# A hybrid attention, retention and mixture-of-experts layer on one core: smaller first transfers, and one gather moved ahead of the bias products

## The chip, the cores and the metric

The kernel runs on 1 core of one Trainium2 chip. The metric is the device time of one execution in microseconds (us), as a median of several runs. Before the change it is 1058.08 us, the median of 3 runs that lie between 1056.56 and 1059.06 us.

## The reference

One layer over 272 tokens (16 meta tokens and 256 frames; 48 pad slots in front of them are masked), width 1024, everything in float32:

```python
xn   = rms_norm(h, norm_mix_g)
proj = xn @ w_in                       # 512 q, 128 k, 128 v, and 4 x 512 for retention
attn = window attention with sinks, ALiBi, QK-norm (8 heads, 2 kv heads)
ret  = chunkwise retention (4 heads of 128), group norm, * silu(gate)
h    = h + [attn | ret] @ w_out
xf   = rms_norm(h, norm_ffn_g)
top 4 of 32 experts per token, softmax over the 4 logits -> combine[t, e]
for e in range(32):
    gu = xf @ w_gate_up[e] + b_gate_up[e]              # 1024 x 2048
    y  = ((clip(up) + 1) * gate * sigmoid(1.702 * gate)) @ w_down[e] + b_down[e]
    h += combine[:, e] * y
```

All 32 experts' weights are read, whatever the router chooses: 32 x (8 + 4) MB.

## The kernel before

The whole kernel is written by hand for the five engines, with semaphores; the order in each engine's program is the order of the work.

**The start.** The transposed input `xT` (128 partitions, 8 blocks of 272 columns, one block for each 128 of the 1024 input features; such a block is called a k step here) is loaded in four parts of two k steps. In front of the first part lie 8 columns with the gain of the norm. VectorE multiplies each part by the gain (L835) and increments `xg_gain`. The first 768 columns of `w_in` (512 query columns, then 256 key and value columns) are loaded in 8 transfers of one k step each. The two hardware queues share these loads: SyncE's queue issues the weights of k step 0 (L456) and then `xT` parts 1, 2 and 3 (L459), ScalarE's queue issues `xT` part 0 (L639) and then the weights of k steps 1 to 7 (L641). SyncE then waits for the weights of k step 3 and issues the plain `x` for the norm's sums of squares (L461 to L464) and the rest of `w_in` in 1 MB chunks (L452).

**TensorE at the start.** It multiplies ones by ones 8 times (L1361), which gives no result that is used. Then `keys_values(k)` (L1368) and `queries(k)` (L1373) run in the order kv 0, kv 1, q 0, kv 2, kv 3, q 1, kv 4, kv 5, q 2, kv 6, kv 7, then the meta tokens (L1235) and q 3 to q 7. `keys_values(k)` waits for the gain and for the weights `kv_part[k]`. `queries` has no wait of its own. A float32 product shows as two matmul records in the trace.

**The mixer.** Projections of the retention (L1267, L1264, L1227), attention and retention follow, then `w_out` (L1477) and the router. The rest of the `w_in` chunks and `w_out` go through the slots of one buffer, the ring. TensorE gives slots back with `chunk_used`.

**The experts.** The ring holds 10 slots of 2 MB. SyncE waits until TensorE has released a slot (`chunk_used`, and for the first ones `ret_ps`, `pv_ps` or `mix_ready`; the waits are at L513 to L516 in `wait_mixer`) and then issues the next expert weights (L486 for 4 MB, L491 for 2 MB, L500, L503 and L508 for `w_down`). For each expert TensorE gathers the 64 chosen tokens by a product with a selection matrix (L1600 for the first expert, L1593 in `gather` for the others), adds the bias by a small bfloat16 product (L1560 in `add_bias`, which waits until VectorE has read the banks 0 and 1 of the expert before: `gu_read`, L1115 and L1116), multiplies by gate and up weights (L1625, 8 k steps, a slot is released after every second one) and by the down weights (L1644).

`expert_step(n, ...)` works ahead: it computes gate and up of expert n + 1 and the down product of expert n, and it gathers half of the tokens' features for a later expert (`gather_part`). The first call (`early`: group 0, u = 0) runs `add_bias`, k steps 0 and 1, then `gather_part`, then k steps 2 to 7. All other calls run `gather_part` first.

**The end.** `last_step` multiplies by the last rows as they land. ScalarE copies one half of the last result to `y[0]` (L775, semaphore `y_sb`), VectorE the other half to `y[1]` (L1167, semaphore `y_last`). TensorE waits for both, and then spreads the result over the tokens: two products with `y[0]`, two with `y[1]` (L1766, L1767). VectorE adds them to `h` (L1192) and four stores follow.

Of the kernel before, what the change touches and what calls it, by code (L numbers as in the profile page):

```python
# [23 lines left out]
ALU = mybir.AluOpType  # L24
# [5 lines left out]
KT = D // P  # L30
# [39 lines left out]
PRE = len(IN_CHUNKS) + 4  # L70
START = 3
RING_ORDER = (2, 3, 6, 7, 4, 5, 8, 9, 0, 1)

# [149 lines left out]
def build(nc, a):  # L223
    ctx = ExitStack()
    with ctx:
# [3 lines left out]
        def sem(name):  # L229
            return ctx.enter_context(nc.semaphore(name))  # L230
# [109 lines left out]
        def col(n):  # L340
# [14 lines left out]
            sem(f"loaded_{n}") for n in ("x", "table", "mixer_table", "bias", "bdown"))  # L355
        ld_xT, kv_part = [sem(f"loaded_xT{j}") for j in range(4)], [sem(f"kv_q_weights{k}") for k in range(KT)]
        stored = sem("stored")
# [55 lines left out]
        def start_weights(k):  # L413

            return ring[:, k * 768:(k + 1) * 768]
# [30 lines left out]
        def _(sp):  # L446
# [8 lines left out]
            w_kv = a["w_in"][0].rearrange("(k p) n -> p k n", p=P)  # L455
            sp.dma_start(start_weights(0), w_kv[:, 0, 0:768]).then_inc(kv_part[0], 16)  # L456
            for j in range(1, 4):
                cs = slice(KT + 2 * j * KEYS, KT + (2 * j + 2) * KEYS)
                sp.dma_start(xT_room[:, cs], a["xT"][:, cs]).then_inc(ld_xT[j], 16)  # L459
# [175 lines left out]
        def _(act):  # L635
            S = nc.scalar
            w_kv = a["w_in"][0].rearrange("(k p) n -> p k n", p=P)
            cs = slice(0, KT + 2 * KEYS)
            act.dma_start(xT_room[:, cs], a["xT"][:, cs]).then_inc(ld_xT[0], 16)  # L639
            for k in range(1, KT):  # L640
# [167 lines left out]
        def _(dve):  # L808
# [18 lines left out]
            def spread_cols(ap, n, w):  # L827

                return ap.unsqueeze(2).broadcast_to([ap.shape[0], n, w])

            V.memset(y[0], 0.0).then_inc(y_zero, 1)

            for k in range(0, KT, 2):
                dve.wait_ge(ld_xT[k // 2], 16)
                V.tensor_tensor(xT[:, k:k + 2, :], xT[:, k:k + 2, :], spread_cols(gain[:, k:k + 2], 2, KEYS), ALU.mult).then_inc(xg_gain, 1)  # L835
            dve.wait_ge(ld_x, 16 * 6)
# [361 lines left out]
        def _(pe):  # L1198
# [160 lines left out]
            pe.wait_ge(ones_set, 1)  # L1359
            for i in range(8):  # L1360
                T.matmul(bank[6][:, 0:P], ones[:], ones[:], start=True, stop=True)  # L1361
            def keys_values(k):

                if k % 2 == 0:
                    pe.wait_ge(xg_gain, k // 2 + 1)
                pe.wait_ge(kv_part[k], 16)
                for t in range(NT):
                    T.matmul(bank[t][:, 0:256], xT[:, k, tok(t)], start_weights(k)[:, 512:768], start=(k == 0), stop=(k == KT - 1))  # L1368

            def queries(k):  # L1370

                for t in range(NT):
                    ins = T.matmul(bank[2 + t][:], tok_q(xT[:, k, :], t), start_weights(k)[:, 0:512], start=(k == 0), stop=(k == KT - 1))  # L1373
                return ins
# [284 lines left out]
            def expert_step(n, m, g, r, u, end=0):  # L1659
# [23 lines left out]
                rows = slice(CAP if lead else 0, P)  # L1683
                if end < 2 and not early:
                    gather_part()
# [4 lines left out]
                for k in range(KT):  # L1690
                    if early and k == 2:
                        gather_part()
                    if k == 2 and end == 2:
# [43 lines left out]
            with pe.Fori(0, limit) as r:  # L1737
# [25 lines left out]
                pe.wait_ge(y_sb, r * E + (E + 1))  # L1763
                pe.wait_ge(y_last, r + 1)
                for j in range(2):
                    T.matmul(bank[6 + j][:], selT[:, 0, :], y[j], start=True, stop=True).then_inc(last_ps, 1)  # L1766
                    T.matmul(bank[(2, 4)[j]][:], selT[:, 1, :], y[j], start=True, stop=True).then_inc(last_ps, 1)  # L1767
# [31 lines left out]
```

## Time and profile before

| | |
|---|---|
| Median of 3 runs | 1058.08 us (1056.56 to 1059.06) |
| The profiled execution | 1059.45 us |
| Its span, first to last instruction | 1057.5 us |
| TensorE busy (PE) | 996.2 us, 94% |
| VectorE (DVE), ScalarE (ACT), GpSimd (POOL) busy | 242.0, 123.0, 32.3 us |
| Moved by DMA | 425.55 MB, mean 402 GB/s |
| Share of q1 (SyncE's queue) in the time of the 16 DMA engines | 94.5% |
| Share of q10 (ScalarE's queue) | 0.7% |

Busy time is the sum over one engine's instructions; the engines run beside each other, so a busy engine need not be the one that sets the end. The profile also gives the chain of work that ended last, followed back from the last instruction through whatever released each step. In a timeline row the first number is the start, the second how long the merged group took, and what stands in brackets at the end is how long the engine had been idle and who ended it.

### The profile page before, as it was taken

The numbers are of one execution on the slowest core, as the hardware profiler recorded it, in microseconds if no ns is written. First come the engines' busy times: TensorE is split into PE (matmuls) and PEld (weight loads), VectorE is DVE, ScalarE is ACT, GpSimd is POOL, SyncE is SP. The second block draws the span as 40 slices with busy tenths as digits, with TensorE's granted clock in tenths as the row PEclk, the third lists the DMA queues.
The fourth block names the chain that finished last, engine by engine and source line by source line (L and its number), as shares of the span: only waits on it lengthen the run. The fifth ranks groups of instructions, "written<-read, shape, count | busy, mean of one in ns | idle before, by whom it ended". The sixth has DMA issues, their size and how long they took to land.

```text
span 1057.5 us, 11529 instructions
## 1 busy us (share of the span) xinstructions
PE 996.2 (94%) x4709; PEld 415.3 (39%) x4709; DVE 242.0 (23%) x568; ACT 123.0 (12%) x239; POOL 32.3 (3%) x32
## 2 busy tenths in 40 slices
PE   9999999999999999989989898999999898989998
PEld 6765454333333333333333233333333332333332
DVE  2442542221212121212121121112121211211222
ACT  2132131110101010100101010000001010100011
POOL 0710100000000000000000000000000000000000
PEclk9999999999999999999999999999999999999999
DMA  9923799999999999999999999999999999999996
GB/s 328 382 99 159 320 365 392 426 428 427 429 434 430 431 433 431 429 429 434 431 431 431 433 433 430 433 431 433 431 431 433 433 430 433 433 430 427 427 426 270
DMA packets 26782, 425.55 MB, mean 402 GB/s; under 512 B 2656, under 2 KB 2656, under 8 KB 11040
## 3 DMA queue, kind: packets, MB, share of 16 engines
q1 hardware_dynamic: 25552, 422.02, 94.5%
q10 hardware_dynamic: 1200, 3.10, 0.7%
q8 instruction: 22, 0.36, 0.1%
q14 instruction: 8, 0.07, 0.0%
HBM read 424.06 MB, written 1.05 MB: 402 GB/s over the span
## 4 chain that ended last, share of the span: by engine, by line
PE 60%; DMA 38%; DVE 0%; issue 0%; SPq 0%; DVEq 0%
DMA ring<-in_w_down 35%; PE bank L1625 24%; PE bank L1644 12%; PE bank L1605 4%; PE bank L1593 4%; DMA ring<-in_w_gate_up 3%; PE bank L1227 3%; PE bank L1477 3%; PE bank L1267 1%; PE bank L1373 1%; PE bank L1264 1%; PE bank L1560 1%; PE bank L1637 1%; PE bank L1368 1%; PE bank L1284 1%; PE bank L1274 0%
## 5 line engine op out<-in xcount | busy, mean ns | idle before, releaser
L1625 PE MATMUL bank<-ring,xT 128*64 128x512 f32 x2048 | 456.9, 598 | 19.0 <-DMA ring<-in_w_gate_up 18.4
L1625 PEld LDWEIGHTS bank<-ring,xT 128*64 128x64 f32 x2048 | 142.9, 137 | 291.2 <-issue 259.0
L1644 PE MATMUL bank<-ring,xT 128*64 128x512 f32 x992 | 224.3, 605 | 34.3 <-DMA ring<-in_w_down 34.3
L1644 PEld LDWEIGHTS bank<-ring,xT 128*64 128x64 f32 x992 | 70.4, 139 | 185.1 <-issue 131.5
L1115 DVE TENSOR_SCALAR area<-bank 128x512 f32<-128x512 f32 x32 | 22.1, 692 | 331.9 <-PE bank L1625 331.9
L1129 DVE TENSOR_TENSOR h<-h,bank 128x512 f32<-128x512 f32 x64 | 41.1, 684 | 149.1 <-PE bank L1605 147.2
L1083 DVE TENSOR_TENSOR xT<-bank,table 128x512 f32<-128x512 f32 x30 | 20.7, 691 | 211.2 <-PE bank L1593 211.2
L1593 PEld LDWEIGHTS bank<-area,xr 128*128 128x128 f32 x480 | 55.8, 191 | 24.3 <-issue 24.3
L1593 PE MATMUL bank<-area,xr 128*128 128x128 f32 x480 | 61.6, 281 | 0.0
L764 ACT COPY xT<-bank 128x512 f32<-128x512 f32 x31 | 18.1, 585 | 307.4 <-PE bank L1637 307.4
L760 ACT ACTIVATE area<-area 128x512 f32<-128x512 f32 x32 | 20.2, 630 | 248.1 <-DVE area L1115 248.1
L769 ACT COPY area<-bank 64x512 f32<-64x512 f32 x31 | 17.9, 578 | 212.5 <-PE bank L1644 212.5
L1605 PE MATMUL bank<-area 128*128 128x512 f32 (+1 forms) x64 | 33.1, 598 | 0.0
L1605 PE MATMUL bank<-late,area 128*128 128x512 f32 (+1 forms) x64 | 32.7, 592 | 0.0
L1227 PE MATMUL bank<-ring,xT 128*128 128x512 f32 x64 | 30.0, 596 | 0.0
L1477 PE MATMUL bank<-ring,xT 128*128 128x512 f32 x64 | 28.9, 594 | 0.0
L1637 PEld LDWEIGHTS bank<-table,area 128*128 128x128 f32 x128 | 17.8, 208 | 26.0 <-issue 26.0
L1637 PE MATMUL bank<-table,area 128*128 128x128 f32 x128 | 23.9, 309 | 0.0
L1560 PE MATMUL bank<-bias,area 96*64 96x512 bf16 x132 | 21.2, 399 | 1.5 <-DVE area L1116 1.5
L1119 DVE SCALAR_TENSOR_TENSOR area<-area 128x512 f32<-128x512 f32 x32 | 22.2, 692 | 1.1
L1122 DVE TENSOR_TENSOR area<-area 128x512 f32<-128x512 f32 x32 | 22.1, 692 | 1.1
L1116 DVE TENSOR_SCALAR area<-bank 128x512 f32<-128x512 f32 x32 | 21.8, 680 | 0.0
(211 smaller groups left out, 470.2 us busy)
## 6 DMA issues: line engine op xcount, KB each, us to landing
ring<-in_w_gate_up SPq DMA_DIRECT2D x48, 4096.0 KB, 31.6
ring<-in_w_down SPq DMA_DIRECT2D x23, 4096.0 KB, 31.7
ring<-in_w_gate_up SPq DMA_DIRECT2D x32, 2048.0 KB, 16.9
ring<-in_w_down SPq DMA_DIRECT2D x16, 2048.0 KB, 16.4
ring<-in_w_in SPq DMA_DIRECT2D x8, 1024.0 KB, 16.4
ring<-in_w_out SPq DMA_DIRECT2D x4, 1024.0 KB, 14.9
ring<-in_w_in ACTq DMA_DIRECT2D x7, 384.0 KB, 8.0
ring<-in_w_down SPq DMA_DIRECT2D x2, 1024.0 KB, 24.3
```

What stands on the lines that cost most here:

```text
L1115: V.tensor_scalar(gate, bank[0][:], LIMIT, None, ALU.min).then_inc(gate_sb, 1)
L1119: V.scalar_tensor_tensor(up, up, 1.0, gate, ALU.add, ALU.mult).then_inc(dv, 1)
L1122: V.tensor_tensor(up, up, sig, ALU.mult).then_inc(act_sb, 1)
L1129: V.tensor_tensor(o, o, bank[6 + j][:], ALU.add).then_inc(add_sb, 1)
L1227: ins = T.matmul(bank[(1, 7)[t] if g == VR else 2 * (g % 2) + t][:, 0:w], lhs, rhs, start=(k == 0), stop=(k == KT - 1))
L1477: return T.matmul(bank[OUT_BANKS[2 * t + j]][:], xT[:, k, t * P:(t + 1) * P], out_chunk(k)[:, (k % 2) * D + j * 512:(k % 2) * D + (j + 1) ...
L1560: T.matmul(bank[f][CAP * j:CAP * (j + 1), :], pick, half_cols(bias[:, f * FF:(f + 1) * FF], j), start=True, stop=False)
L1593: ins = T.matmul(bank[4][:, k * P:(k + 1) * P], xr[:, t, js[h0 + k]], sel[:, t, :], start=(t == 0), stop=(t == NT - 1))
L1605: ins = T.matmul(bank[6 + j][:], selT[rows, t, :], y[j][rows, :], start=True, stop=True)
L1625: ins = T.matmul(bank[f][CAP * j:CAP * (j + 1), :], lhs, half_cols(src[:, c0:c0 + FF], j), start=False, stop=(k == KT - 1))
L1637: ins = T.transpose(bank[3][:, i * P:(i + 1) * P], up[:, i:512:4], ident)
L1644: ins = T.matmul(o[j][CAP * j:CAP * (j + 1), :], left[:, i, CAP * c:CAP * (c + 1)], src[:, i * D + j * 512:i * D + (j + 1) * 512], start=( ...
```

## The change

Three things are changed. (1) The first k step is loaded in smaller pieces: `xT` is now in five parts of 1, 1, 2, 2 and 2 k steps, the first two on ScalarE's queue; the weights of k step 0 are in two transfers on SyncE's queue, the key and value columns first with a semaphore of their own. VectorE multiplies by the gain part by part, and TensorE's waits follow. The products of ones are 6 instead of 8. (2) In the first `expert_step` the gather stands ahead of `add_bias`, as in the other calls. (3) At the end, `y_last` is waited for only ahead of the products with `y[1]`.

```diff
+X_PARTS = ((0, 1), (1, 2), (2, 4), (4, 6), (6, 8))
...
-            sp.dma_start(start_weights(0), w_kv[:, 0, 0:768]).then_inc(kv_part[0], 16)
-            for j in range(1, 4):
-                cs = slice(KT + 2 * j * KEYS, KT + (2 * j + 2) * KEYS)
+            sp.dma_start(start_weights(0)[:, 512:768], w_kv[:, 0, 512:768]).then_inc(first_kv, 16)
+            sp.dma_start(start_weights(0)[:, 0:512], w_kv[:, 0, 0:512]).then_inc(kv_part[0], 16)
+            for j in range(2, len(X_PARTS)):
+                cs = slice(KT + X_PARTS[j][0] * KEYS, KT + X_PARTS[j][1] * KEYS)
                 sp.dma_start(xT_room[:, cs], a["xT"][:, cs]).then_inc(ld_xT[j], 16)
...
-            cs = slice(0, KT + 2 * KEYS)
-            act.dma_start(xT_room[:, cs], a["xT"][:, cs]).then_inc(ld_xT[0], 16)
+            for j, cs in enumerate((slice(0, KT + KEYS), slice(KT + KEYS, KT + 2 * KEYS))):
+                act.dma_start(xT_room[:, cs], a["xT"][:, cs]).then_inc(ld_xT[j], 16)
...
-            for k in range(0, KT, 2):
-                dve.wait_ge(ld_xT[k // 2], 16)
-                V.tensor_tensor(xT[:, k:k + 2, :], xT[:, k:k + 2, :], spread_cols(gain[:, k:k + 2], 2, KEYS), ALU.mult).then_inc(xg_gain, 1)
+            for j, (k0, k1) in enumerate(X_PARTS):
+                dve.wait_ge(ld_xT[j], 16)
+                V.tensor_tensor(xT[:, k0:k1, :], xT[:, k0:k1, :], spread_cols(gain[:, k0:k1], k1 - k0, KEYS), ALU.mult).then_inc(xg_gain, 1)
...
-            for i in range(8):
+            for i in range(6):
                 T.matmul(bank[6][:, 0:P], ones[:], ones[:], start=True, stop=True)
             def keys_values(k):
 
-                if k % 2 == 0:
-                    pe.wait_ge(xg_gain, k // 2 + 1)
-                pe.wait_ge(kv_part[k], 16)
+                pe.wait_ge(xg_gain, 1 + sum(1 for k0, _ in X_PARTS[1:] if k0 <= k))
+                if k:
+                    pe.wait_ge(kv_part[k], 16)
+                else:
+                    pe.wait_ge(first_kv, 16)
...
             def queries(k):
 
+                if k == 0:
+                    pe.wait_ge(kv_part[0], 16)
...
-                if end < 2 and not early:
+                if end < 2:
                     gather_part()
...
                 for k in range(KT):
-                    if early and k == 2:
-                        gather_part()
...
-                pe.wait_ge(y_last, r + 1)
                 for j in range(2):
+                    if j:
+                        pe.wait_ge(y_last, r + 1)
                     T.matmul(bank[6 + j][:], selT[:, 0, :], y[j], start=True, stop=True).then_inc(last_ps, 1)
```

## Rows read from the trace of the kernel before

**Rows 1.** Chain that ended last: shares by engine; then one piece (start, length, what).
```profile
PE 60%; DMA 38%; DVE 0%; issue 0%; SPq 0%; DVEq 0%
...
398.62 26.40 DMA ring<-in_w_down
```
**Rows 2.** Stages: stretch, length, busy PE, PEld, DVE, ACT, POOL, clock, DMA, GB/s.
```profile
154.00:184.00 30.00, 28.44 (x148) 12.44 (x148) 7.11 (x20) 2.87 (x4) 0.00 (x0) 1.00 0.97 375
...
189.00:398.00 209.00, 209.00 (x1006) 81.50 (x1004) 45.53 (x99) 20.38 (x37) 0.00 (x0) 1.00 1.01 430
398.00:1040.00 642.00, 588.83 (x2776) 222.23 (x2772) 124.41 (x271) 57.52 (x101) 0.00 (x0) 0.99 1.00 431
```
**Rows 3.** Waits of SyncE's queue: who for whom, us in total, times, longest.
```profile
SPq L513 <- PE bank L1235: 40.2, 1, 40.2
```
**Rows 4.** Timeline of TensorE at the start.
```profile
1.17 3.79 PE L1361 MATMUL bank<-ones 128*128 128x128 f32 x16 [1.17 <-POOL ones L587]
5.72 3.78 PE L1368 MATMUL bank<-ring,xT 128*128 128x256 f32 x8 [0.76 <-DVE xT L835]
9.29 2.60 PE L1373 MATMUL bank<-ring,xT 128*128 128x512 f32 x4
11.73 1.89 PE L1368 MATMUL bank<-ring,xT 128*128 128x256 f32 x8
13.46 1.88 PE L1373 MATMUL bank<-ring,xT 128*128 128x512 f32 x4
```
**Rows 5.** Two stages at the start, columns as in rows 2.
```profile
0.00:3.00 3.00, 1.83 (x8) 1.83 (x9) 0.48 (x1) 0.00 (x0) 1.61 (x8) 1.00 0.36 72
3.00:4.20 1.20, 1.20 (x8) 1.20 (x7) 0.00 (x0) 0.00 (x0) 0.00 (x0) 1.00 1.00 379
```
**Rows 6.** DMAs issued at 0.75, 0.75 and 1.20 us; the last number is us to landing.
```profile
ring<-in_w_in SPq DMA_DIRECT2D x1, 384.0 KB, 4.0
xT<-in_xT ACTq DMA_DIRECT2D x1, 276.0 KB, 4.2
ring<-in_w_in ACTq DMA_DIRECT2D x1, 384.0 KB, 5.5
```
**Rows 7.** Timeline of VectorE at the start.
```profile
4.93 0.73 DVE L835 TENSOR_TENSOR xT<-xT 128x544 f32<-128x544 f32 x1 [3.53 <-DMA xT<-in_xT]
```
**Rows 8.** Second retention-key chunk: its DMA, issued at 15.90 us, and its first product.
```profile
ring<-in_w_in SPq DMA_DIRECT2D x1, 1024.0 KB, 18.1
...
38.22 7.60 PE L1267 MATMUL bank<-xT,ring 128*128 128x272 f32 x32
```
**Rows 9.** Timeline of TensorE around the first `expert_step`.
```profile
166.99 1.94 PE L1625 MATMUL bank<-ring,xT 128*64 128x512 f32 x8
170.41 0.64 PE L1560 MATMUL bank<-bias,area 96*64 96x512 bf16 x4 [1.48 <-DVE area L1116]
170.86 3.63 PE L1625 MATMUL bank<-ring,xT 128*64 128x512 f32 x16
174.42 2.05 PE L1593 MATMUL bank<-area,xr 128*128 128x128 f32 x16
176.40 3.65 PE L1625 MATMUL bank<-ring,xT 128*64 128x512 f32 x16
```
**Rows 10.** DMAs issued at 168.97, 174.52 and 180.10 us; the last number is us to landing.
```profile
ring<-in_w_gate_up SPq DMA_DIRECT2D x1, 2048.0 KB, 9.5
ring<-in_w_down SPq DMA_DIRECT2D x1, 2048.0 KB, 9.3
ring<-in_w_down SPq DMA_DIRECT2D x1, 2048.0 KB, 9.1
```
**Rows 11.** Timeline at the end: the two copies and the first product behind them.
```profile
1049.82 0.69 DVE L1167 COPY late<-bank 64x512 f32<-64x512 f32 x1 [13.98 <-PE bank L1644]
1049.82 0.58 ACT L775 COPY area<-bank 64x512 f32<-64x512 f32 x1 [6.22 <-PE bank L1644]
1050.67 1.10 PE L1766 MATMUL bank<-area 128*128 128x512 f32 x2 [0.89 <-DVE late L1167]
```

More of the change, by code:

```diff
@@ L355, in build @@
             sem(f"loaded_{n}") for n in ("x", "table", "mixer_table", "bias", "bdown"))
-        ld_xT, kv_part = [sem(f"loaded_xT{j}") for j in range(4)], [sem(f"kv_q_weights{k}") for k in range(KT)]
+        ld_xT, kv_part = [sem(f"loaded_xT{j}") for j in range(len(X_PARTS))], [sem(f"kv_q_weights{k}") for k in range(KT)]
+        first_kv = sem("first_kv_weights")
         stored = sem("stored")
```

## The prediction

> **What bounds the kernel now.** I read the chain of waits first, then the stages, then the waits of SyncE's queue. The chain is 60% TensorE and 38% DMA, and its first long piece of DMA starts at 398.62 us [rows 1]. So there are two regimes. Up to 398 us TensorE has no gap that matters: it is busy for 209.00 of 209 us from 189 to 398 us. Beyond that it is busy for 588.83 of 642 us only, while the DMA engines stay full at 431 GB/s [rows 2]. The reader is to see a third thing in these rows: the DMA is already as full, with 430 GB/s, from 189 us on, long before TensorE begins to wait for it. From about 189 us on the end is therefore set by the DMA alone: what it still has to bring, at 430 GB/s. A faster TensorE behind that point gains nothing.
>
> Ahead of it the DMA is held back. From 154 to 184 us it moves 375 GB/s [rows 2], because a new 2 MB transfer can only be issued when TensorE releases a slot. In the mixer it stands still longer: SyncE's queue waits 40.2 us in one wait for a product of TensorE [rows 3]. TensorE releases, the transfers follow, the backlog that lasts to the end begins. A microsecond that TensorE gains at the start is thus a microsecond at the end, if nothing in the mixer takes it back; one gained after about 180 us is worth nothing; and around 175 us it has to be worked out transfer by transfer.
>
> Does the mixer take it back? It would if TensorE met its input. The second chunk of the retention keys lands at 15.90 + 18.1 = 34.0 us and is first used at 38.22 us [rows 8], 4.2 us later; I take that for the narrowest place, so a gain of up to 4 us passes.
>
> **Part 1, the start: gain 0.38 us.** In the trace the first real product starts at 5.72 us, behind the multiplication by the gain, which starts at 4.93 us and takes 0.73 us [rows 4, 7]. It waits for 276 KB of `xT` (0.75 + 4.2 = 4.95 us) and 384 KB of weights (4.75 us) [rows 6].
>
> When do the small ones land? The pair of before is 676 thousand bytes. The DMA moved 3.00 x 72 = 216 thousand by 3.00 us and 379 for each us after that [rows 5], so the pair was through at 3.00 + 460 / 379 = 4.21 us, and the landings were 0.54 and 0.74 us behind that. The new pair is 128 KB of weights and 140 KB of `xT` (280 columns), 274 thousand bytes: through at 3.00 + 58 / 379 = 3.15 us, landed at 3.7 to 3.9 us. The gain over 272 instead of 544 columns is half of 0.73 us. The first product could start at about 4.25 us (3.9 + 0.37). The 16 records of the products of ones took 3.79 us [rows 4]; 12 of them end at about 4.0 us and are not in the way. Bounds: not before 4.0 us for that reason, and not after 5.35 us (the old landing with the shorter multiplication). I take 4.25 us, 1.47 us earlier than before.
>
> The next k step doesn't follow. Its 384 KB landed at 1.20 + 5.5 = 6.70 us [rows 6]. The same bytes stand ahead of it in both queues as before, and ScalarE's queue issues one transfer more, so it lands no earlier. k step 0 needs 8 / 2 = 4 records. The first 8 took 9.29 - 5.72 = 3.57 us, 0.446 us each; the 8 from 11.73 to 13.46 us took 0.216 us each [rows 4]. That is the clock: the granted clock column shows 1.00 [rows 5], but the spacing is that of 1.2 GHz first and of 2.4 GHz later. k step 0 then runs from 4.25 to 6.04 us, and TensorE waits until 6.75 us, where before it started k step 1 at 7.50 us (5.72 + 4 x 0.446).
>
> Where does the clock rise? The four records of q 0 took 11.73 - 9.29 = 2.44 us; at the low clock they would take 3.57, at the high one 1.79; so 1.31 us of it were slow, and the rise is at 10.6 us, after 4.88 us of unbroken work. Before, 4.88 us of slow work was done by then. After, with the rise at the same place: 1.79 + (10.6 - 6.75) = 5.64 us. The difference of 0.76 us is slow work, worth 0.38 us at the high clock. So an early start of 1.47 us shrinks twice: once in the wait for k step 1, once as it is done at half speed. Edits that cost nothing: the extra issue on each queue and the fifth multiplication lie beside TensorE's products and behind the first landing. Bounds for the whole part: +2.4 and -0.8 us, worked out under the rivals.
>
> The Trainium skill, DMA: Bandwidth & Descriptors, section Anatomy of one DMA, gives a transfer a fixed cost of about 2.0 us and 436 GB/s on top. By that, as an estimate, the 140 KB would land 2.3 us after their issue, at 3.1 us instead of 3.9. The trace puts the 276 KB at 4.2 us where the formula has 2.6, so the start of a program is slower than it. By the formula the first product would be at 4.0 us, held by the products of ones, and the sum 0.02 us better, since the wait for k step 1 swallows the rest.
>
> **Part 2, the gather: gain 0.1 us.** The last product of the head ends at 166.99 + 1.94 = 168.93 us; then TensorE waits for VectorE, and the bias products start at 170.41 us; k steps 0 and 1 run from 170.86 to 174.42, the gather to 176.40 us [rows 9]. After: the gather (1.98 us) fills the wait, from 168.93 to 170.91; the bias products (0.45 us to the next) to 171.36; k steps 0 and 1 (3.56 us) to 174.92 us. Its inputs are there: the last k steps of the head wait for VectorE to have read the same bank, and the selection for the next experts stands ahead of the work that VectorE does during the wait. k step 2 starts at 174.92 instead of 176.40 us: TensorE gains 1.48 us.
>
> But this is the place where only releases count. The release behind k step 1 comes at 174.92 instead of 174.42: 0.50 us later. The next, behind k step 3, comes 1.48 us earlier. The DMAs issued at 174.52 and 180.10 us landed at 183.8 and 189.2 us [rows 10]. After: issued at 175.0, landed 9.3 us later at 184.3 us; the second is issued at 178.6 us and can't land before 184.3 + 4.88 = 189.2 us (2.097 MB at 430 GB/s). That is where it landed before. From there on the DMA is full. The gain of TensorE is thus nearly all lost: the DMA was starved by the first of the two releases, and this one gets worse. Bounds: +1.48 us if all of it counted, -0.8 us if the first landing is late by 0.5 and the two after it keep the wider spacing of before (5.4 us) for 0.3 more. I take 0.1 us, nearer to the worked landings than to either end.
>
> **Part 3, the end: gain 0.1 us.** The copy of VectorE ends at 1050.51 us, that of ScalarE at 1050.40 us, and the first product starts at 1050.67 us [rows 11]. Without the wait for VectorE it starts 0.1 us sooner, and the other two products come 1.7 us later anyway. Bounds 0 and 0.16 us.
>
> **The sum.** 0.38 + 0.1 + 0.1 = 0.58 us. From the profiled execution's 1059.45 us (span 1057.5 and 1.95 around it) that is 1058.9 us. That execution lies 1.37 us over the median of the runs, 1058.08 us, so on the median's scale it is 1057.5 us.
>
> **Rivals.** *The clock rises early.* Products of ones end at 4.0 us and k step 0 starts at 4.25 us, where before there was a gap of 0.76 us [rows 4]. If the rise comes behind this nearly unbroken work from 1.17 to 6.04 us (4.9 us) as it came behind the 4.88 us of before, TensorE is at 2.4 GHz from k step 1 on. That runs 6.75 to 7.6, q 0 to 9.35, k steps 2 and 3 to 11.1 us, against 13.46 us [rows 4]: a gain of 2.4 us, with the other parts 2.6 us: 1055.5 us. For it: the two stretches are as long as each other. Against: the seam of 0.25 us. The Trainium skill, TensorE: Matmul & The Clock Gate, section What's actually happening, states that the rise follows a counter which runs free of the kernel, so that one kernel has a different number of slow matmuls from run to run. By that this rival and the next would both turn up in some runs of either kernel; the three runs here span 2.5 us, which neither bears out nor excludes it.
>
> *The clock rises late: slower.* The wait between k steps 0 and 1 breaks the work a second time. If the rise again comes behind a stretch like that of before and k step 1's weights come late, at 7.4 us (one more issue of about 0.45 us ahead, and packets of half the size), the rise is at 12.28 us. Slow work done by then: 1.79 + 4.88 = 6.67 us; before, 4.88 + 2 x 1.68 = 8.24. The loss is 0.79 us, with part 3 and a bad part 2 (-0.5) 1.2 us: 1059.3 us. It decides from the landing of k step 1 at about 6.75 us on: there, with the rise at 11.63 us, it loses 0.14 us, and each us later costs one half.
>
> *The gather counts in full.* If the DMA had some slack between 175 and 189 us that I don't see, the 1.48 us come through: 0.38 + 1.48 + 0.1, 1056.1 us. Against it: the landings 5.4 us apart leave 0.5 us each, not 1.5.
>
> *The change doesn't do what it says:* the first pair lands as late as before, as the first packets and not the bytes set it. The first product is then at 5.35 us, everything else as above: 1057.8 us, not to be told from the forecast by the time.
>
> **How the numbers follow.** A change of 0.2%, 2.1 us, is what a measurement of this kernel can tell from none. Chances: forecast with the rival of a late first landing 0.50; early clock 0.20; gather in full 0.08; late clock 0.22. The predicted time is 1057.5 us. The range reaches down to the early clock, 1055.4 us, and up over the late clock, 1059.6 us, with the runs' own spread. Faster by over 0.2% (below 1056.0) is most of the early clock and a third of the gather: 0.20. Slower by over 0.2% (above 1060.2) is the bad end of the late clock: 0.06. The rest, 0.74, is no change.
>
> **What would show it.** The first L1368 at about 4.25 us, a gap ahead of the fifth record until about 6.75 us, spacing of 0.45 us up to the rise. L1593 ahead of L1560 in the gap at 169 us, bias products without a wait, the release behind k step 1 later by 0.5 us, and landings of the two `w_down` transfers in step with before. TensorE at 38 us ahead of before by some 0.4 us, with the first DMA-ended piece of the chain earlier and the DMA at 430 GB/s from there. It would be wrong if k step 1 had no wait, if TensorE were 2 us ahead at 38 us, or if the DMA were full at 175 us.

## The result and the profile after

The change makes the kernel slower: 1060.08 us, the median of 15 runs (1057.09 to 1062.13), against 1058.33 us of 15 runs before (1056.56 to 1059.13). The ratio is 1.0018, with a 95% interval from 1.0011 to 1.0025. The prediction of 1057.5 us, range 1055.4 to 1059.6 us, was wrong in size and in sign. The difference of 0.18% is small: it lies just below the 0.2% that the prediction took for the least that can be told, but the interval of 15 runs each leaves 1 out. One execution of x1_on_sync_all, below, took 5840.8 us, where its others took 1056.73 to 1059.13 us; it counts in no ratio. Nearly all of the loss comes from the first 14 us. TensorE's timeline of the kernel after (start, how long the merged group took, and in brackets the idle time ahead of it and who ended it):

```profile
1.17 2.93 PE L1364 MATMUL bank<-ones 128*128 128x128 f32 x12 [1.17 <-POOL ones L590]
4.25 2.07 PE L1373 MATMUL bank<-ring,xT 128*128 128x256 f32 x4 [0.15 <-DVE xT L838]
8.00 2.05 PE L1373 MATMUL bank<-ring,xT 128*128 128x256 f32 x4 [1.67 <-DMA ring<-in_w_in]
9.84 3.62 PE L1380 MATMUL bank<-ring,xT 128*128 128x512 f32 x4
13.25 1.98 PE L1373 MATMUL bank<-ring,xT 128*128 128x256 f32 x8
15.07 1.88 PE L1380 MATMUL bank<-ring,xT 128*128 128x512 f32 x4
```

These lines answer to [rows 4]; L1373 is now `keys_values`, L1380 `queries`. The first product starts at 4.25 us, as worked out. But k step 1 starts at 8.00 us, where before it started at 7.50 us and where I had put 6.75 us. The four records of q 0 take 13.25 - 9.84 = 3.41 us, the half clock throughout; before it was 2.44 us [rows 4]. The 8 records from 13.25 us take 1.82 us, nearly the 1.73 us of the full clock, so the rise is at about 13.4 us and not at 10.6. The trace's record of the granted clock has its first entry, a rise to 1.00, at 13.42 us here and at 10.73 us in the trace of before. (Ahead of that entry the clock column of a stage also shows 1.00; the spacing of the records shows the half clock there.) The DMAs of the kernel after issued at 0.74, 0.75 and 1.68 us (the last number is us to landing):

```profile
ring<-in_w_in SPq DMA_DIRECT2D x1, 128.0 KB, 2.8
xT<-in_xT ACTq DMA_DIRECT2D x1, 140.0 KB, 3.0
ring<-in_w_in ACTq DMA_DIRECT2D x1, 384.0 KB, 6.2
```

The small pair lands at 3.5 and 3.75 us [rows 6 of before: 4.75 and 4.95]. The weights of k step 1 land at 1.68 + 6.2 = 7.88 us, 1.2 us later than the 6.70 of before. The first long piece in the chain of waits of the kernel after is now just this transfer, where before it was the 276 KB of `xT` from 0.75 us (start, length, what):

```profile
1.68 6.18 DMA ring<-in_w_in
...
31.93 7.33 PE bank L1270 x32
```

Three stages of the kernel after, columns as in [rows 2] (length, busy of the five engines, clock, DMA share, GB/s):

```profile
4.00:7.00 3.00, 2.17 (x5) 1.17 (x4) 0.64 (x2) 1.27 (x1) 0.00 (x0) 1.00 0.98 335
...
154.00:184.00 30.00, 29.93 (x155) 12.58 (x152) 7.28 (x24) 4.15 (x5) 0.00 (x0) 1.00 0.93 365
...
189.00:398.00 209.00, 209.00 (x1004) 81.48 (x1002) 45.45 (x98) 20.29 (x37) 0.00 (x0) 1.00 1.01 430
```

Behind the start the two kernels keep their distance: the first retention-key product starts at 31.76 us instead of 30.16, and the DMA is full with 430 GB/s from 189 us on as before [rows 2]. Around the first expert step:

```profile
168.60 1.94 PE L1632 MATMUL bank<-ring,xT 128*64 128x512 f32 x8
170.47 2.05 PE L1600 MATMUL bank<-area,xr 128*128 128x128 f32 x16
172.45 0.64 PE L1567 MATMUL bank<-bias,area 96*64 96x512 bf16 x4
172.93 7.04 PE L1632 MATMUL bank<-ring,xT 128*64 128x512 f32 x32
179.90 0.75 PE L1644 MATMUL bank<-table,area 128*128 128x128 f32 x4
```

TensorE comes 1.61 us late (168.60 against 166.99 us [rows 9]); the gather fills the wait for VectorE and nothing idles. The transposes of the next step (L1644) start at 179.90 us, their counterpart before (L1637) at 179.99 us: TensorE is back in step. The two issues of `w_down` behind it, in the timeline of SyncE's queue, and then what they took to landing (last number):

```profile
176.58 0.33 SPq L511 DMA_DIRECT2D ring<-in_w_down  x1
180.01 0.33 SPq L511 DMA_DIRECT2D ring<-in_w_down  x1
```
```profile
ring<-in_w_down SPq DMA_DIRECT2D x1, 2048.0 KB, 9.2
...
ring<-in_w_down SPq DMA_DIRECT2D x1, 2048.0 KB, 10.6
```

They land at 185.8 and 190.6 us, 2.0 and 1.4 us later than before (183.8 and 189.2 [rows 10]), though TensorE has caught up at that point. The DMA has not, and it sets the end: the first product with the last rows starts at 1043.31 us, 1.09 us later than before.

### The profile page after: what moved, and what is told of

It reads as the page before. It is cut to its first block, busy times and chain, and to the rows that moved or that the text cites. A ratio compares the mean times of both kernels' runs of the same rounds, so it can differ in the third digit from the quotient of the medians.

```text
span 1058.4 us, 11528 instructions
## 1 busy us (share of the span) xinstructions
PE 1002.1 (95%) x4705; PEld 415.7 (39%) x4705; DVE 242.0 (23%) x569; ACT 123.0 (12%) x239; POOL 32.3 (3%) x32
## 4 chain that ended last, share of the span: by engine, by line
PE 60%; DMA 39%; issue 0%; DVE 0%; SPq 0%; ACTq 0%; ACT 0%; DVEq 0%
DMA ring<-in_w_down 35%; PE bank L1632 24%; PE bank L1651 12%; PE bank L1612 4%; PE bank L1600 4%; DMA ring<-in_w_gate_up 3%; PE bank L1230 3%; PE bank L1484 3%; PE bank L1380 1%; PE bank L1270 1%; PE bank L1267 1%; PE bank L1567 1%; PE bank L1644 1%; PE bank L1373 1%; DMA ring<-in_w_in 1%; PE bank L1287 1%
## 5 line engine op out<-in xcount | busy, mean ns | idle before, releaser
L1651 PE MATMUL bank<-ring,xT 128*64 128x512 f32 x992 | 222.8, 601 | 27.4 <-DMA ring<-in_w_down 27.4
L1651 PEld LDWEIGHTS bank<-ring,xT 128*64 128x64 f32 x992 | 70.0, 138 | 177.3 <-issue 130.3
L1644 PEld LDWEIGHTS bank<-table,area 128*128 128x128 f32 x128 | 17.8, 208 | 26.0 <-issue 26.0
L1644 PE MATMUL bank<-table,area 128*128 128x128 f32 x128 | 23.9, 309 | 0.0
```

Source lines behind the costliest of these rows:

```text
L1644: ins = T.transpose(bank[3][:, i * P:(i + 1) * P], up[:, i:512:4], ident)
L1651: ins = T.matmul(o[j][CAP * j:CAP * (j + 1), :], left[:, i, CAP * c:CAP * (c + 1)], src[:, i * D + j * 512:i * D + (j + 1) * 512], start=( ...
```

## The experiments

Eleven runs, one of them the change once more, in three groups; each group ran beside the kernel before on one chip. All columns but the last are of the one profiled execution, in us. "Rise" is the first entry in the trace's record of the granted clock, where it goes to full; "start" is the first retention-key product, "late" the first product with the last rows (L1644 before, L1651 in the change).

| kernel | weights of k step 1 land | rise | start | late | ratio to before (95%) |
|---|---|---|---|---|---|
| before | 6.70 | 10.73 | 30.16 | 1042.22 | 1 |
| the change | 7.88 | 13.42 | 31.76 | 1043.31 | 1.0018 (1.0011 to 1.0025) |
| after_again | 8.2 | 4.24, again 14.47 | 32.46 | 1045.13 | 1.0017 (1.0006 to 1.0027) |
| front_only | 7.2 | 5.74 | 28.42 | 1040.41 | 1.0022 (1.0011 to 1.0032) |
| gather_only | 6.9 | 9.22 | 29.42 | 1042.10 | 0.9992 (0.9982 to 1.0001) |
| before_10ones | 6.8 | 5.93 | 27.97 | 1040.12 | 0.9990 (0.9982 to 0.9999) |
| x_split | 7.8 | 5.88 | 29.01 | 1042.29 | 1.0003 (0.9994 to 1.0012) |
| w_split | 6.0 | 5.91 | 27.45 | 1039.41 | 0.9990 (0.9981 to 0.9999) |
| after_bridge | 8.7 | 7.40 | 29.89 | 1041.78 | 1.0005 (0.9996 to 1.0014) |
| ones10_gather_end | 6.8 | 4.35 | 27.91 | 1039.87 | 0.9993 (0.9984 to 1.0002) |
| x1_on_sync | 5.1 | 4.32 | 28.64 | 1039.62 | 0.9994 (0.9984 to 1.0003) |
| x1_on_sync_all | 5.0 | 4.43 | 28.52 | 1039.69 | 0.9997 (0.9988 to 1.0005) |
| w_split_gather_end | 5.8 | 6.23 | 27.54 | 1039.66 | 0.9991 (0.9983 to 1.0000) |

A start that is early by 1.7 to 2.7 us is at the end of the profiled executions early by 1.8 to 2.8 us (front_only, before_10ones, w_split, ones10_gather_end). In x_split and gather_only it is not (1.2 and 0.7 us early, 0.1 late and 0.1 early at the end), and in the two x1_on_sync kernels it grows (1.5 and 1.6 us early, 2.6 and 2.5 at the end): between start and end one execution can gain or lose some 1 us more. The profiled execution of before, at 1059.45 us, is itself one of the longer ones of its kernel. One profile says little of a difference below that; the ratios decide.

**front_only: part 1 alone.** The diff of part 1 as shown above; the gather and the wait for `y_last` as before.

> The change's part 1 alone (smaller first transfers, 6 products of ones); the first expert step and the end as before. Theory A: in the trace of after the weights of k step 1 land at 7.9 us instead of 6.7, TensorE stands idle from 6.3 to 8.0 us, stays at half clock until 13.4 instead of 10.6 us, and the 1.6 us lost by the first product of the retention keys (31.9 against 30.3 us) reach the end. Then this kernel is 1.2 to 2.0 us slower than before, with k step 1's weights at 7.5 to 8.2 us. Rival B: the loss at the end comes from the gather's late release; then this kernel is within 0.5 us of before whatever its start looks like. Rival C: the late landing was an accident of one execution; then k step 1's weights land at about 6.7 us and the first retention-key product starts within 0.5 us of 30.3 us.

Measured: ratio 1.0022, median 1060.57 against 1058.90 us. Part 1 alone shows the whole loss; rival B falls. Of rival C the profile shows an instructive half, for this execution was the fastest of the kernel (1057.60 us):

```profile
4.30 1.82 PE L1373 MATMUL bank<-ring,xT 128*128 128x256 f32 x4 [0.20 <-DVE xT L838]
7.34 1.10 PE L1373 MATMUL bank<-ring,xT 128*128 128x256 f32 x4 [1.22 <-DMA ring<-in_w_in]
8.28 1.88 PE L1380 MATMUL bank<-ring,xT 128*128 128x512 f32 x4
```

The wait is there and the weights land at 1.68 + 5.5 = 7.2 us, yet k step 1 runs at full clock (0.94 us for 4 records) at once. That is the rival "the clock rises early" of the prediction: the rise is recorded at 5.74 us, ahead of the wait. So the landing is late here too, and the clock's rise differs from one execution to the next: this kernel's runs reach from 1057.6 to 1062.5 us, where those of before in the same group reach from 1056.4 to 1060.0. That it is the rise which spreads them is read from the few profiled executions; the others have no trace.

**after_again: the whole change once more.**

> The whole change once more, unaltered, for a second profile beside the others. Theory A: 1.3 to 2.2 us slower than before, k step 1's weights land at 7.5 to 8.2 us again, idle of 1.2 to 2 us ahead of them, the clock at half until 12 us or later. Rival C: they land at about 6.7 us and the idle is 0.5 us or less in this profile.

Measured: ratio 1.0017; the landing at 1.69 + 6.5 = 8.2 us, the idle 3.04 us. The profiled execution took 1062.21 us and shows how the gap costs even after an early rise:

```profile
4.14 1.16 PE L1373 MATMUL bank<-ring,xT 128*128 128x256 f32 x4
8.34 2.05 PE L1373 MATMUL bank<-ring,xT 128*128 128x256 f32 x4 [3.04 <-DMA ring<-in_w_in]
10.18 3.62 PE L1380 MATMUL bank<-ring,xT 128*128 128x512 f32 x4
```

k step 0 is done in 1.16 us, nearly all of it at the full clock, which rises at 4.24 us; then TensorE is idle for 3.04 us, and k step 1 is slow again. The record of the clock has the fall at 7.65 us, within that wait, and the second rise at 14.47 us. Two stages of this execution show the granted clock fall in that idle time, to 0.82 in the mean of one and 0.50 in the next (the third number from the end):

```profile
7.00:8.00 1.00, 0.00 (x0) 0.00 (x0) 0.21 (x1) 0.79 (x1) 0.00 (x0) 0.82 1.00 391
8.00:9.00 1.00, 0.66 (x2) 0.60 (x3) 0.51 (x1) 0.00 (x0) 0.00 (x0) 0.50 1.02 402
```

**gather_only: part 2 alone.**

> Part 2 alone: the gather ahead of the bias products in the first expert step, everything else as before. Theory A: TensorE gains 1.5 us behind the second pair of k steps, the release behind the first pair comes 0.5 us later, and the end doesn't move: within 0.5 us of before. Rival B: the later release starves the DMA and costs the end 1 us or more. Rival D: the 1.5 us of TensorE come through, 1.0 to 1.5 us faster.

Measured: ratio 0.9992, interval 0.9982 to 1.0001: no effect that can be told, at most 1.9 us faster. In its trace (start 0.74 us earlier than before) the gather runs from 168.13 us with no idle, and the release behind k step 1 comes 0.45 us later measured from its own start, the next 1.70 us earlier. The two `w_down` transfers land at 184.1 and 189.0 us, against 183.8 and 189.2 [rows 10]; with the 0.74 us of the start they should have come at 183.1 and 188.5. TensorE's gain of 1.5 us is not in the DMA, whose two landings are 1.0 and 0.5 us behind what the start alone would give. Theory A holds as far as the noise lets one see; rival B, a cost of 1 us or more, is outside the interval; D (1.0 to 1.5 us faster) isn't excluded by this run alone, but by the pairs below.

**before_10ones: no gap ahead of the first product.**

```diff
-            for i in range(8):
+            for i in range(10):
                 T.matmul(bank[6][:, 0:P], ones[:], ones[:], start=True, stop=True)
```

> The kernel before with 10 instead of 8 products of ones, so that TensorE has no gap between them (end at 5.9 us) and the first product. Theory E (the clock rises behind unbroken work): the spacing falls to 0.22 us earlier than at 10.6 us, by up to 3 us, and the end is 0.5 to 1.5 us earlier than before. Rival F (the rise doesn't care for the gap of 0.8 us): the rise stays at 10 to 11 us in the mean and the end is 0 to 0.3 us later, for the products of ones now end 0.2 us behind the first data.

Measured: ratio 0.9990 (0.9982 to 0.9999), median 1057.20 us. In TensorE's timeline the products of ones now run into the first real one:

```profile
1.17 4.64 PE L1361 MATMUL bank<-ones 128*128 128x128 f32 x20 [1.17 <-POOL ones L587]
5.60 2.39 PE L1368 MATMUL bank<-ring,xT 128*128 128x256 f32 x8
7.83 1.88 PE L1373 MATMUL bank<-ring,xT 128*128 128x512 f32 x4
```

The 8 records of k steps 0 and 1 take 7.83 - 5.60 = 2.23 us, where they took 3.57 [rows 4]; the four of q 0 take 1.71 us. The clock rises at 5.93 us, 4.8 us earlier than in the profile of before, with the gap of 0.76 us [rows 4] closed. That is what theory E expects of the spacing and of the end (1.0 us earlier); rival F falls. How much of it is the gap, and how much the two products more, this run alone doesn't part: in ones10_gather_end, which has 10 as well, the rise comes at 4.35 us, among the products of ones, and a gap of 0.46 us behind it does no harm. The two profiles with 8 products and a gap of 0.76 and 0.80 us (before and gather_only) have the rise at 10.73 and 9.22 us; w_split and x_split, with 8 and a gap of 0.13 and 0.30 us, at 5.91 and 5.88 us.

**x_split and w_split: each split by itself.** Both with 8 products of ones, gather and end as before. x_split keeps the weights of k step 0 in one transfer, w_split keeps `xT` in four parts:

```diff
 x_split
-            sp.dma_start(start_weights(0)[:, 512:768], w_kv[:, 0, 512:768]).then_inc(first_kv, 16)
-            sp.dma_start(start_weights(0)[:, 0:512], w_kv[:, 0, 0:512]).then_inc(kv_part[0], 16)
+            sp.dma_start(start_weights(0), w_kv[:, 0, 0:768]).then_inc(kv_part[0], 16)
 w_split
-X_PARTS = ((0, 1), (1, 2), (2, 4), (4, 6), (6, 8))
+X_PARTS = ((0, 2), (2, 4), (4, 6), (6, 8))
```

> Only the first part of xT is split in two (one k step each) on ScalarE's queue; weights of k step 0 in one transfer, 8 products of ones, gather and end as before. Theory A1 (any additional small transfer in front slows what follows): k step 1's weights land at 7.2 us or later and the DMA moves less than 400 GB/s from 4 to 7 us. Theory A2 (it is the split of the weights' rows, 1 KB and 2 KB instead of 3 KB): they land at 6.8 to 7.1 us, and the end is within 0.7 us of before.

> Only the weights of k step 0 are split (key and value columns, then query columns) on SyncE's queue; xT's first part in one transfer, 8 products of ones, gather and end as before. Theory A1: k step 1's weights land at 7.2 us or later, DMA below 400 GB/s from 4 to 7 us. Theory A2: the same here, and not in x_split. If neither of the two alone shows it, it needs both (the count of small transfers in flight).

Neither A1 nor A2: the two do opposite things. In x_split the weights of k step 1 land at 1.69 + 6.1 = 7.8 us, with the DMA at 405 GB/s from 4 to 7 us, so not slow (the DMA issued at 1.69 us, then the stage, columns as in [rows 2]):

```profile
ring<-in_w_in ACTq DMA_DIRECT2D x1, 384.0 KB, 6.1
```
```profile
4.00:7.00 3.00, 2.38 (x9) 1.57 (x8) 1.52 (x3) 1.28 (x1) 0.00 (x0) 1.00 1.05 405
```

The products of k step 1 start at 7.93 us there, at the full clock. In w_split they land earlier than before (the DMA issued at 1.20 us, then TensorE's timeline):

```profile
ring<-in_w_in ACTq DMA_DIRECT2D x1, 384.0 KB, 4.8
```
```profile
5.09 2.38 PE L1373 MATMUL bank<-ring,xT 128*128 128x256 f32 x8
7.31 1.88 PE L1380 MATMUL bank<-ring,xT 128*128 128x512 f32 x4
```

1.20 + 4.8 = 6.0 us; the first product starts at 5.09 us, 0.13 us behind the products of ones, k step 1 has no wait, and the full clock is there by 7.31 us. w_split's median is 1056.73 us in a group where before has 1058.37; it is one of the two splits of part 1, and the better one.

What tells them apart is whose packets are small. Each transfer is one row for each of 128 partitions, and each row is a packet, so a transfer cut in two has twice the packets: the page of x_split counts 26926 packets, that of before 26782, which is 128 rows and 16 packets of 4 bytes more. If the two queues take turns packet by packet, then until ScalarE's queue has brought its 256 packets (`xT` and the weights of k step 1, 660 KB) SyncE's has brought 256 of its own: 656 KB before, but 384 KB in w_split. That is 279 thousand bytes less at 408 GB/s, 0.7 us, and 0.7 us is measured (6.0 for 6.7). In x_split ScalarE's queue needs 384 turns, SyncE's brings 928 KB meanwhile, 0.7 us more; measured 1.1 us.

The trace's records of single packets bear this out. By the time ScalarE's queue has started its 128th packet of 3 KB (as many as k step 1 has), the two queues together have started 1.446 MB in the trace of before, 1.154 MB in w_split and 1.703 MB in x_split. In the change it is 1.446 MB again: its two splits cancel each other. The Trainium skill, DMA: Bandwidth & Descriptors, section Queues, rings and completion order, states that each DMA engine goes round the queue rows that have work and drains a whole packet of one row before it switches; its packet is a bundle of typically 9 to 17 descriptors, where the trace counts one for each row. The sums above come out alike with turns of either size, so the two landings agree with it and don't tell the size.

**The last of the 16 engines.** A transfer raises its semaphore 16 times, which I take for once by each of the 16 DMA engines, and has landed with the last. The trace has the time of each (us). The last column counts the packets that started between 4 and 7 us and took 0.4 us or more; the others of 2 and 3 KB took 0.09 and 0.12 us in the median.

| kernel | 1st | 10th | 12th | 15th | 16th | slow packets |
|---|---|---|---|---|---|---|
| before | 6.38 | 6.59 | 6.61 | 6.69 | 6.75 | 0 |
| w_split | 5.24 | 5.55 | 5.57 | 5.88 | 5.96 | 0 |
| x_split | 6.88 | 7.48 | 7.53 | 7.72 | 7.80 | 0 |
| x1_on_sync | 4.69 | 4.87 | 4.92 | 5.06 | 5.10 | 1 |
| front_only | 6.06 | 6.29 | 6.35 | 6.43 | 7.21 | 1 |
| the change | 6.11 | 6.68 | 7.46 | 7.77 | 7.86 | 8 |
| after_again | 6.16 | 6.74 | 7.71 | 7.93 | 8.20 | 12 |
| after_bridge | 5.87 | 6.30 | 6.97 | 8.08 | 8.68 | 8 |

In w_split and x_split all engines move together, and by as much as the turns say or a little more. With both splits on their old queues (the last four rows) ten of the 16 engines are done at most 0.15 us later than in before, and the last of the other six comes 0.5 to 1.9 us later. That is how the landing comes to be late in these kernels. It goes with slow packets: single ones take 0.4 to 1.2 us. The records don't say on which engine they ran, but where none of them is, no engine is late. Why they take so long, no run here shows.

**x1_on_sync: the same transfers, one of them on the other queue.**

```diff
+            cs = slice(KT + KEYS, KT + 2 * KEYS)
+            sp.dma_start(xT_room[:, cs], a["xT"][:, cs]).then_inc(ld_xT[1], 16)
             sp.dma_start(start_weights(0)[:, 0:512], w_kv[:, 0, 0:512]).then_inc(kv_part[0], 16)
...
-            for j, cs in enumerate((slice(0, KT + KEYS), slice(KT + KEYS, KT + 2 * KEYS))):
-                act.dma_start(xT_room[:, cs], a["xT"][:, cs]).then_inc(ld_xT[j], 16)
+            cs = slice(0, KT + KEYS)
+            act.dma_start(xT_room[:, cs], a["xT"][:, cs]).then_inc(ld_xT[0], 16)
```

> Part 1 with the second piece of xT (k step 1) moved from ScalarE's queue to SyncE's, between the two pieces of the weights of k step 0, so that k step 1's weights stand behind 140 KB and 128 packets instead of 276 KB and 256 packets; gather and end as before. Theory H (the two queues take turns packet by packet, so what counts is the packets ahead in one's own queue and the size of the other's): k step 1's weights land at 5.3 to 6.2 us, the wait ahead of k step 1 is under 0.4 us, the clock rises by 8 us, and the end is 1 to 2 us earlier than before. Rival I (more small transfers at the start slow the DMA as a whole): the DMA moves less than 350 GB/s from 4 to 7 us, the weights land at 6.7 us or later, and the end is no earlier than before.

Measured: the weights of k step 1 land at 1.20 + 3.9 = 5.1 us, even ahead of theory H's range; moving one small transfer brought them from 7.9 to 5.1. Against front_only the 15th engine is done 1.37 us earlier (5.06 for 6.43 us), and the two queues had started 0.862 MB for 1.398 at the 128th packet, 536 thousand bytes less, 1.3 us at 400 GB/s: that much is the turns, the rest is the late engines. Rival I falls, with 391 GB/s from 4 to 7 us. k step 1 has no wait, and the clock rises at 4.32 us:

```profile
4.09 2.25 PE L1375 MATMUL bank<-ring,xT 128*128 128x256 f32 x8
7.63 1.98 PE L1382 MATMUL bank<-ring,xT 128*128 128x512 f32 x4 [1.29 <-DMA ring<-in_w_in]
10.11 1.99 PE L1375 MATMUL bank<-ring,xT 128*128 128x256 f32 x8 [0.49 <-DVE xT L840]
```

But a new wait takes its place: the query columns of k step 0, now third on SyncE's queue, land at 7.6 us, and the `xT` part behind them is late too. The single increments show a late engine here as well: 15 of the 16 for the query columns are in by 6.19 us, the last at 7.59. H holds for the landing and misses the gain: ratio 0.9994 (0.9984 to 1.0003), no difference from before, though 0.0028 below front_only, its counterpart with the transfer on the old queue (another group, each against its own before).

**after_bridge: the change with 4 products of ones in the wait.**

```diff
             for k in range(KT):
                 keys_values(k)
+                if k == 0:
+                    for i in range(4):
+                        T.matmul(bank[6][:, 0:P], ones[:], ones[:], start=True, stop=True)
```

> The whole change with 4 more products of ones between k steps 0 and 1, where TensorE waits for the weights: about 1.9 us at half clock. Theory A (the gap costs by the late rise of the clock, not by itself): the weights land at 7.2 to 8.3 us as without the bridge, but the spacing is 0.22 us from k step 1 or soon after, and the end is 1.5 to 3 us earlier than with the change alone, 0 to 1 us earlier than before. Rival G (the gap costs by itself, the clock rises at its own time): no difference from the change alone, 1.3 to 2.2 us slower than before.

Measured: ratio 1.0005 (0.9996 to 1.0014) where the change has 1.0017 and 1.0018, so some 1.3 us are back, though the weights came later than ever:

```profile
6.00 1.73 PE L1387 MATMUL bank<-ones 128*128 128x128 f32 x8
8.81 1.10 PE L1373 MATMUL bank<-ring,xT 128*128 128x256 f32 x4 [1.09 <-DMA ring<-in_w_in]
9.75 1.88 PE L1380 MATMUL bank<-ring,xT 128*128 128x512 f32 x4
```

They landed at 1.68 + 7.0 = 8.7 us, k step 1 started 0.8 us later than in the change, and yet it took 0.94 us for 4 records, and q 0 1.72 instead of 3.41: the clock rose at 7.40 us, among the added products. The start is at 29.89 us instead of 31.76. None of the 11 executions took over 1059.52 us; of the change, of after_again and of front_only 25 of 38 did. So rival G, no difference from the change, doesn't fit: the larger part of the change's loss goes with the clock. The intervals of the ratios (0.9996 to 1.0014, and 1.0011 to 1.0025 for the change, on another chip) still touch, so the size of 1.3 us is rough. Theory A's own figures aren't met either (1.5 to 3 us earlier than the change, 0 to 1 us earlier than before), as the bridge leaves a wait of 1.09 us.

**Parts 2 and 3 on other starts.** The gather and the late wait for `y_last`, as in the change, added to before_10ones, w_split and x1_on_sync.

> The kernel before with 10 products of ones, the gather ahead of the bias products, and y_last waited for late: parts 2 and 3 of the change on an unsplit start. Theory: the median of the 10 products alone (1.0 to 1.7 us faster than before) and 0.1 to 0.3 us more. If the gather's later release costs, it is slower than the 10 products alone by 0.5 us or more.

> Only the weights of k step 0 split, 8 products of ones, with the gather ahead of the bias products and y_last late. As w_split (a median 1.2 to 1.7 us below before) and 0 to 0.3 us more; k step 1's weights land at 6.0 us again (5.8 to 6.3). If that landing was an accident, 6.7 us and no gain at the start.

> The same with the gather ahead of the bias products and y_last late, so the whole change with one transfer moved to the other queue. Theory H: as x1_on_sync and 0 to 0.3 us earlier still, 2.5 to 4 us faster than the change. If the gather's later release costs, 0.5 us slower than x1_on_sync.

Measured: ones10_gather_end 0.9993 against 0.9990 of before_10ones, w_split_gather_end 0.9991 against 0.9990 of w_split, x1_on_sync_all 0.9997 against 0.9994 of x1_on_sync (this pair on one chip, medians 1057.54, without the execution of 5840.8 us, and 1057.50 us), the change 1.0018 and 1.0017 against 1.0022 of front_only. The four pairs differ by +0.3, +0.1, +0.3 and -0.5 us. With intervals of 0.1% to either side a pair is good to about 1.5 us and the mean of four, 0.05 us, to about 0.7; with gather_only, at -0.8 us, it is -0.1 us. So the gather and the later wait at the end are worth nothing that can be told, and the 1.5 us that TensorE gains don't reach the end. The 2.5 to 4 us that x1_on_sync_all was to be faster than the change are about 2.2 us. The landing at 5.8 us in w_split_gather_end repeats the early one of w_split.

No version beats w_split (1056.73 us, 0.9990) clearly; w_split_gather_end (1057.13) and before_10ones (1057.20) can't be told from it. All three lie about 0.1% below the kernel before, with intervals that end at 0.9999 or 1.0000, and about 0.27% below the change.

## Why the prediction was wrong

- *What bounds the kernel* was read rightly. Time at the start passes through the mixer: TensorE came 1.60 us late to the retention keys and 1.61 us late to the first expert step. Time that TensorE gains after 175 us brought nothing that the pairs above can tell.
- *The first product at 4.25 us*: 4.25 us. The side estimate from the Trainium skill, DMA: Bandwidth & Descriptors, section Anatomy of one DMA, had the 140 KB at 3.1 us; they landed at 3.75. Its formula is fitted to transfers that GpSimd issues, and these are issued by ScalarE.
- *k step 1 at 6.75 us*: 8.00 us. **This is the step that failed first.** "The same bytes stand ahead of it in both queues as before" holds to the last kilobyte (1.446 MB started in both traces, as the two splits cancel). What failed is "so it lands no earlier": a lower bound was taken for the landing itself, and the wait for k step 1 was put at 0.7 us (6.04 to 6.75) where it was 1.7 us (to 8.00). The bytes set when most of the 16 engines are done; the landing waits for the last one. In the four profiles with both splits on their old queues the last engine came at 7.2 to 8.7 us, where before had 6.75.
- *The rise at 10.6 us, the gain 0.38 us*: the rise at 13.4 us, and a loss. "With the rise at the same place" is the second thing that failed: it had no ground, once the wait breaks TensorE's work a second time. The formula of the prediction holds with the right landing and the right rise. Slow work by 13.4 us: 1.79 + 5.4 = 7.2 us; before, 4.88 + 2 x 2.8 = 10.5; half of the difference is 1.65 us, and 1.60 us is measured. So the gain of 0.38 us became a loss of 1.6 us in this execution, by two terms that each count half: the landing (1.25 us later than forecast, 0.6 us) and the rise (2.8 us later, 1.4 us). The prediction also took a slow q 0 for 3.57 us, where the slow ones of the change and of after_again take 3.41; that puts the rise of before at 10.7 instead of 10.6 us and changes little.
- *The rival "the clock rises late"* had the right place and the right mechanism, at a chance of 0.22 and a price of 0.8 us for the start. Its landing of 7.4 us was too early and its rise at 12.28 us too. It comes nearest to what the change's own profile shows. The prediction named TensorE's second gap, but in the forecast it gave it no effect on the rise.
- *The rival "the clock rises early"* happens as well, in single executions: front_only's profile has the rise at 5.74 us and after_again's at 4.24 us, the latter only to lose it in the wait. The runs of before alone gather about 1057 and 1059 us, which fits a mix of early and late rises, though only the profiled executions show their clock. So the median of few runs can move by a microsecond without any change.
- *Part 2, 0.1 us*: TensorE gained 1.5 us as worked out; the release behind k step 1 came 2.06 us later than before (176.58 for 174.52), 0.45 us more than the 1.61 us of the start; the DMA kept nothing. The pairs can't tell 0.1 us from nothing.
- *Part 3, 0.1 us*: the first of the last products starts 1051.61 - 1050.88 = 0.73 us behind the copies' start, now behind ScalarE's copy, and 0.85 us before [rows 11]. The gain of 0.12 us is in the trace and too small for the time.

What stays open: why single packets take 0.4 to 1.2 us from 4 to 7 us in the kernels with both splits on their old queues. They go with the low rate of the DMA as a whole (304 to 335 GB/s with 8 to 12 such packets, 396 with one), but x1_on_sync, with as many transfers, has one such packet and 391 GB/s, and each split alone has none and 405 and 408 GB/s. The turns of the two queues leave the change where before was; the 0.5 to 2.0 us by which its kernels are late are these late engines.

## What to carry to other kernels

Count the packets ahead of a transfer in its own queue, and the bytes that the other queue brings in as many turns: here a split ahead in the own queue cost 1.1 us, and one on the other queue gained 0.7 us. Take a landing for what it is, the last of 16 engines, and don't put a lower bound in the sum as if it were the value. An early first product is worth little if a gap follows before the clock has risen; look for the second wait before you shorten the first, and price it at the clock it delays. And when TensorE waits at all for DMA later on, ask which release feeds the transfer that sets the end: TensorE's gain behind that point is only idle time moved.

## What the hardware showed that was not expected

- Two more products of ones without any use (10 for 8), which close or shorten a gap of 0.76 us ahead of the first product, went with a rise from half to full clock at 5.93 and 4.35 us in two profiles, where the two with 8 and that gap have 10.73 and 9.22 us. The ratios are 0.9990 (0.9982 to 0.9999) and 0.9993 (0.9984 to 1.0002): the cheapest edit of all, for about 0.1%.
- An idle stretch of 3.04 us took the clock back from full to half before k step 1 (after_again). One of 1.22 us behind the rise did not (front_only).
- A transfer over 16 engines can be held by one of them: in front_only 15 were done by 6.43 us and the last at 7.21, with a single packet of 0.56 us between 4 and 7 us where the usual one of 3 KB takes 0.12.
- The 140 KB of `xT` landed in 2.8 to 3.0 us beside 128 KB on the other queue, but in 4.0 us beside 384 KB (x_split), hardly sooner than 276 KB did (4.2 us [rows 6]): at the start, too, a small transfer is as late as its neighbour is large.
